# The low half of the second key group's weights, formed on VectorE instead of GpSimd

### Which function is being tuned?

```python
h = _rmsnorm(hstream, norm_mix_g)           # 16 meta tokens + 512 tokens, D = 1024
proj = h @ w_in                             # dq | dk | dv | fq | fk | fv | forget | gates, 512 columns a group
dk = _rope(_rmsnorm(dk, diff_knorm_g), T)   # first key group (with rotation)
fk = _rmsnorm(fk, fox_knorm_g)              # second key group (without)
od = attention(dq, dk, dv) ; of = attention(fq, fk, fv, log_decay=cum)
merged = g_a * (y_a @ w_branch_diff) + g_b * (y_b @ w_branch_fox)
x = x + merged @ w_out
x = x + _peer(_rmsnorm(x, norm_ffn_g))      # top 16 experts of 8 heads for each token, gathered rows u and v
```

### What was edited?

DVE forms the low half of group 1's weights, at the places in `order` where ACT forms the high half, and signals it on the semaphore `first_split`. POOL forms those of groups 2 and 3 only; it converts the attention masks ahead of them.

```diff
@@ the matmuls of a key or value item @@
                     if i == 0 and k % 2 == 0:
-                        pe.wait_ge(s["w_split"], 4 * (g - 1) + k // 2 + 1)
+                        if g == 1:
+                            pe.wait_ge(s["first_split"], KD + k // 2 + 1)
+                        else:
+                            pe.wait_ge(s["w_split"], 4 * (g - 2) + k // 2 + 1)
@@ DVE, split @@
                     tt(chunk_lo[0][:, k, :], chunk[0][:, k, :], w_hi[0][:, k, :].bitcast(F32), ALU.subtract).then_inc(s["first_split"], 1)
+                elif g == 1:
+                    ks = slice(2 * k, 2 * k + 2)
+                    dve.wait_ge(s["w_high"], KD + k + 1)
+                    tt(chunk_lo[1][:, ks, :], chunk[1][:, ks, :], w_hi[1][:, ks, :].bitcast(F32), ALU.subtract).then_inc(s["first_split"], 1)
@@ POOL @@
-            for n in range(4, 16):
+            pool.wait_ge(late_in, 16 * 3)
+            nc.gpsimd.tensor_copy(mask_bf[:, :, :].rearrange("p b k -> p (b k)"), mask_stage).then_inc(s["cleared"], 1)
+            for n in range(8, 16):
                 slot, k = (n // 4) % 2, slice(2 * (n % 4), 2 * (n % 4) + 2)
                 pool.wait_ge(s["w_high"], KD + n - 3)
                 nc.gpsimd.tensor_tensor(chunk_lo[slot][:, k, :], chunk[slot][:, k, :], w_hi[slot][:, k, :].bitcast(F32),
                                         ALU.subtract).then_inc(s["w_split"], 1)
-                if n == 7:
-                    pool.wait_ge(late_in, 16 * 3)
-                    nc.gpsimd.tensor_copy(mask_bf[:, :, :].rearrange("p b k -> p (b k)"), mask_stage).then_inc(s["cleared"], 1)
```

### What did one profiled run look like?

How to read it: one execution, slowest core, us unless ns; L and a number is a source line. 1 busy time by engine, 2 the same in 40 slices (tenths; PEclk the granted TensorE clock), 3 DMA queues, 4 the chain that set the end, 5 groups by cost and what they waited for, 6 DMA issues and landing times.

```text
span 420.5 us, 4036 instructions; the slowest of 8 cores (409.8 to 420.5 us)
## 1 busy us (share of the span) xinstructions
PE 312.8 (74%) x1388; PEld 158.9 (38%) x1388; DVE 237.7 (57%) x568; ACT 109.1 (26%) x230; POOL 115.3 (27%) x103
## 2 busy tenths in 40 slices
PE   6894799999999999986975556535646565664665
PEld 5783688668848875522533101000100010100100
DVE  2627987337663231321497988778855446545454
ACT  3654345424742224420124030002100000000000
POOL 1016414310522000000174345724443334333000
PEclk9999699999999999998599667958665556556556
DMA  7999980199009959999779999999999999999992
GB/s 164 307 247 254 332 295 6 39 252 298 13 1 249 319 180 258 310 342 286 273 244 312 337 337 343 337 345 341 340 323 343 334 342 337 345 338 340 334 340 109
DMA packets 32842, 114.01 MB, mean 271 GB/s; under 512 B 3621, under 2 KB 4645, under 8 KB 24629
## 3 DMA queue, kind: packets, MB, share of 16 engines
q0 software_dynamic: 9360, 67.11, 47.0%
q1 hardware_dynamic: 23461, 46.63, 37.2%
HBM read 113.48 MB, written 0.26 MB: 270 GB/s over the span
## 4 chain that ended last, share of the span: by engine, by line
PE 39%; DMA 36%; DVE 11%; SPq 5%; issue 3%; ACT 3%; POOL 1%; DVEq 0%
DMA ring<-uv,idx 29%; PE PS L470 9%; PE PS L419 5%; PE PS L421 5%; PE PS L420 5%; DMA pq_chunk<-w_pq 4%; PE PS L683 4%; DVE dot_junk L1233 3%; DMA wf<-w_in 3%; PE PS L521 2%; SPq L342 2%; DVE sq L1012 1%; PE PS L416 1%; POOL ring L1310 1%; PE PS L417 1%
## 5 line engine op out<-in xcount | busy, mean ns | idle before, releaser
L683 PE MATMUL PS<-ring,diag 128*64 128x512 f32 x256 | 107.9, 949 | 81.3 <-DVE diag L1222 81.3
L1310 POOL DMA_INDIRECT ring<-uv,idx x63 | 73.0, 1159 | 175.4 <-PE PS L683 88.6
L1233 DVE CUSTOM_DVE_ANT_0 dot_junk<-ring,h2dup 128x1024 f32<-128x1024 f32 x64 | 78.3, 1223 | 46.6 <-DMA ring<-uv,idx 46.6
L683 PEld LDWEIGHTS PS<-ring,diag 128*64 128x64 f32 x256 | 17.5, 187 | 170.3 <-DVE diag L1222 166.1
L898 ACT ACTIVATE act<-dots 128x1 f32<-128x1 f32 x64 | 13.0, 203 | 162.9 <-DVE dots L1233 162.9
L419 PE MATMUL PS<-w_hi,h_hi 128*128 128x512 f32 x128 | 51.3, 401 | 3.7 <-DVE chunk_lo L953 3.7
L421 PE MATMUL PS<-chunk_lo,h_hi 128*128 128x512 f32 x128 | 50.0, 390 | 0.0
L420 PE MATMUL PS<-w_hi,h_lo 128*128 128x512 f32 x128 | 49.9, 390 | 0.0
L1269 POOL TENSOR_TENSOR chunk_lo<-chunk,w_hi 128x1024 fp32r<-128x1024 f32 x12 | 31.8, 2659 | 55.8 <-ACT w_hi L710 55.8
L1222 DVE TENSOR_SCALAR diag<-stack,act,gate 128x64 f32<-128x64 f32 x64 | 27.2, 424 | 16.4 <-ACT act L898 16.3
L419 PEld LDWEIGHTS PS<-w_hi,h_hi 128*128 128x128 f32 x128 | 24.0, 188 | 9.3 <-issue 4.6
(11 more groups left out here) (219 smaller groups left out, 355.1 us busy)
## 6 DMA issues: line engine op xcount, KB each, us to landing
chunk<-w_in SPq DMA_DIRECT2D x18, 1024.0 KB, 13.8
pq_chunk<-w_pq SPq DMA_DIRECT2D x8, 1024.0 KB, 17.1
out_chunk<-w_out SPq DMA_DIRECT2D x4, 1024.0 KB, 16.7
xT<-x_t SPq DMA_DIRECT2D x8, 256.0 KB, 7.6
chunk<-w_in SPq DMA_DIRECT2D x8, 256.0 KB, 7.8
xin<-x SPq DMA_DIRECT2D x4, 512.0 KB, 12.0
chunk<-w_bf SPq DMA_DIRECT2D x2, 1024.0 KB, 15.5
chunk<-w_bd SPq DMA_DIRECT2D x2, 1024.0 KB, 8.2
```

What stands on the lines that cost most here:

```text
L683: ins = mm(PS[h * OWN:(h + 1) * OWN, 5 * W:6 * W], diag[:, j % 4, :], ring[j % RING][:, D + h * W:D + (h + 1) * W], start=(j == 0), stop=( ...
L1233: nc.vector.tensor_tensor_reduce(out=dot_junk, in0=ring[j % RING][:, 0:D], in1=h2dup, scale=1.0, scalar=0.0, op0=ALU.mult, op1=ALU.add, ac ...
L1310: nc.gpsimd.indirect_dma_start(ring[j % RING], None, uv, bass.IndirectOffsetOnAxis(ap=idx[:, j:j + 1], axis=0)).then_inc(gathered[j % RING ...
```

### What were the times without the change?

| | us |
|---|---|
| median of 3 runs (lowest, highest) | 421.69 (420.75, 422.7) |
| the profiled execution, own time | 422.35 |
| its span, slowest core (all cores) | 420.5 (409.8 to 420.5) |
| PE busy | 312.8 (74%) |
| DVE busy | 237.7 (57%) |
| ACT busy | 109.1 (26%) |
| POOL busy | 115.3 (27%) |
| POOL splits, line 1269, x12 | 31.8, 2.659 each |
| PE waiting for `heads` from DVE, in all | 6.8, in 2 waits, the longest 5.4 |
| chain that ended last | PE 39%, DMA 36%, DVE 11% |

### What was expected?

TensorE waiting for DVE's normalised keys from 36 to 52 us was taken as the bound; removing POOL delays and adding 5.2 us to DVE gives a 4.7 us lead, 4.2 net: 417.5 us, between 415.3 and 420.3.

### Faster or slower?

Change in run time: -1.3%.

The changed kernel took 416.4 us (median of 10 runs). The ratio to the kernel before is 0.9867, with a 95% interval of 0.9842 to 0.9893; on the 421.69 us of before that is 5.6 us less (4.5 to 6.7).

A forecast was written before the change was run, and what follows sets the result against it.

The forecast's parts named there:

- POOL's four splits: Two POOL blocks of 5.10 and 5.13 us delay DVE's products, about 4.1 us a block; the change removes both.
- The sum along the chain: Forecast times of first, second and third heads: 39.0, 46.0 and 53.0 us, with four DVE subtractions of 1.3 us each.
- First heads: First normalised keys from DVE, for which TensorE waits: end at about 39.0 us instead of 43.0.
- the third heads: Third normalised keys from DVE: come 7.0 us after the second, at 53.0, where TensorE had transposed them at 57.6.
- The lead: TensorE is 4.7 us ahead at the third heads, and this goes through to the expert stage; 4.2 us counted net.
- Its clock probably stays up: TensorE, idle 1.3 us instead of 5.4 before the first heads, probably keeps its clock, granted 0.50 between 44 and 48 us before.
- The half us held back for POOL's next block: A POOL block of the value groups near 62 us may take back up to 1 us; 4.2 us counted net.
- DVE was slow for a reason of its own: Rival: the added 5.2 us only lengthen DVE's full queue, third heads at 61 us, kernel 425.3 us; no separate chance given.
- the clock was the gain: Rival from a follow-up experiment: much of the gain is TensorE's clock staying up, 418 to 419 us; no chance given.

### Why was the prediction right, and where it missed?

**The cause.** The forecast was that DVE's chain sets the time between 36 and 52 us, that it is slow because POOL's four splits hold up DVE's two-input products, and that the loss is worth more than the splits themselves cost DVE. That is shown, and it is the cause of the gain: POOL's reading of SBUF no longer holds DVE up ahead of the transposes that TensorE waits for. The stretch from the end of TensorE's forget-gate logits to its third transposes of keys went from 19.2 us in the kernel before to 14.9 and 14.2 in two traces of the changed one (means of eight cores). With POOL made to do four subtractions of the same size beside the changed kernel, whose results nothing reads, the ratio to before went from 0.9873 to 1.0108, and the stretch from 14.2 to 23.9 us. With POOL made to fill memory for as long, reading nothing, the stretch took 14.4 us and DVE's products kept their time. And the loss is the larger one: with the low half formed by nobody, neither POOL nor DVE, the stretch took 11.2 us, so that POOL's reads had cost it about 8.0 us and DVE's own splits cost 3.0. The Trainium skill states it this way, in SBUF — State Buffer, section Who interferes with whom: "A DVE instruction with two SBUF inputs contends with a GpSimd instruction that reads SBUF, not with one that only writes it". Both traces agree: a pair of products of 0.75 us took 5.04 us beside POOL's subtractions and 0.75 us beside its fills.

**The sum along the chain.** First heads were forecast at about 39.0 us, and their transposes came at 39.15; the second at 46.0, with transposes at 45.70; the third heads at 53.0 and came at 52.19 (51.50 + 0.69, the last product), with their transposes at 53.29. That the last one lies so close to 53.0 is in part luck: DVE was 0.8 us earlier than forecast, and TensorE, which the forecast had waiting for them, came 1.1 us behind them. A split on DVE was estimated at 1.3 us and took 1.217. The lead was written as 4.7 us, where 57.6 less 53.0 is 4.6. The price of DVE's added work was in this sum too, and most of it reached the stretch: 3.0 us of 4 x 1.217 = 4.9.

**"Its clock probably stays up" failed.** TensorE waited only 1.27 and 2.25 us, but its granted clock was 0.78 and 0.79 of full speed from 44 to 52 us on the slowest core: part of that time at 1.2 GHz, the rest at 2.4. TensorE and not DVE was therefore the last to arrive at the third transposes. With filler matmuls (into a bank that nobody reads) in the two waits of the changed kernel, the third transposes came 14.3 to 14.4 us behind the logits in place of 15.3 to 15.5 on six cores each, 1.0 us earlier. What decides whether the clock falls is not shown. In the same trace another core waited just as long, 1.26 and 2.24 us, and kept a clock of 1.00 (its rows are the first two); so did one that didn't wait for the first heads and waited 2.04 us for the second (the last two):

```profile
44.00:48.00 4.00, 2.90 (x15) 2.50 (x16) 3.88 (x5) 0.71 (x3) 0.00 (x0) 1.00 1.04 362
48.00:52.00 4.00, 3.56 (x18) 2.67 (x17) 3.58 (x8) 1.31 (x3) 0.00 (x0) 1.00 0.97 295
...
44.00:48.00 4.00, 3.62 (x18) 3.08 (x19) 3.60 (x6) 0.77 (x3) 0.00 (x0) 1.00 0.99 315
48.00:52.00 4.00, 3.59 (x19) 2.74 (x18) 3.53 (x8) 1.09 (x4) 0.00 (x0) 1.00 0.93 301
```

**The half us held back for POOL's next block was not needed.** The forecast took 4.2 us of the lead of 4.7, as a POOL block near 62 us might take back up to 1. The first split of the value groups did meet DVE, in this pair of rows of the changed kernel, and cost DVE 2.1 us (products of this size took 0.68 us without POOL):

```profile
61.45 2.40 POOL L1278 TENSOR_TENSOR chunk_lo<-chunk,w_hi 128x1024 fp32r<-128x1024 f32 x1 [3.69 <-ACT w_hi L713]
...
61.62 2.77 DVE L1022 TENSOR_TENSOR heads<-heads,sq 16x512 f32<-16x512 f32 x1
```

But TensorE never waited from 52 to 130 us, and the way from the third transposes to the query's matmuls took 60.1 us before and after. Off the critical path the same delay costs nothing.

**The size.** Forecast were 417.5 us, a gain of 4.2 us; measured were 416.4 us and a gain of 5.6 (4.5 to 6.7), so the sum was a little short. It was taken from the slowest core; from the slowest core before to the slowest after, the stretch shrank by 4.5 us (19.87 to 15.42). In the mean of the eight cores it shrank by 4.2 us in one trace of the change (19.2 to 14.9) and by 5.0 in another (14.2). That covers most of the gain. The last 0.6 to 1.4 us of the middle value are not located: the way from the query's matmuls to the first gather differs by up to 7 us from core to core of one kernel, and the interval reaches down to 4.5.

**The rivals.** That DVE was slow for a reason of its own, which would have given 425.3 us, is excluded: its products of 2.89 us took 0.75 with POOL idle and 5.04 with POOL reading again. That the clock was the gain is excluded too: in the kernel before, with filler matmuls that kept the clock between 44 and 48 us at 1.00 on six of the eight cores, the slowest among them, where it had been 0.50 to 0.65 on seven, the time stayed at 0.9982 (0.9957 to 1.0008) of before. Its slow matmuls were followed by a wait for DVE, of 1.42 us on the slowest core, which ended when DVE was done whatever TensorE's speed.

### What carries over to other kernels?

Where an operation of a fixed size takes several times as long as its like elsewhere, look at what the neighbouring engine does at that moment; here POOL's reads cost DVE about 2 us for each POOL operation of 2.5 us, which is more than the 1.2 us that DVE needs to do that operation itself. So work that seems free on an idle POOL is to be priced by the two-input work of DVE beside it, and taken back where DVE is on the critical path; an equal split that stayed on POOL cost DVE 2.1 us, and TensorE waited for nothing behind it. A slow clock is worth mending only if TensorE, and not another engine, is the one that arrives last.

### What did the runs show of the hardware?

POOL and DVE took turns operation by operation. A POOL block of two subtractions held up two DVE products, each until about 0.3 us behind the end of one POOL operation, and no more: with POOL's subtractions for nobody, a pair that came behind the block's start took 5.04 us, against 0.75 alone. POOL lost little to them: 2.52 to 2.72 us each in that run, 2.37 to 2.40 us for most of the splits of the value groups. It lost more to other work of DVE: two splits at 109.75 us in the kernel before took 3.3 us each.

It isn't only products of two tensors. In the kernel before, with POOL reading from 71.22 to 73.62 us, DVE's sum and its reciprocal kept their time, and a scaling of 128x8, which has one tensor and takes 0.23 us elsewhere, ended with POOL's operation at 73.65:

```profile
71.22 2.40 POOL L1269 TENSOR_TENSOR chunk_lo<-chunk,w_hi 128x1024 fp32r<-128x1024 f32 x1 [2.94 <-ACT w_hi L710]
71.76 0.69 DVE L981 TENSOR_REDUCE ss<-squares 128x8 f32<-128x512 f32 x1 [0.77 <-ACT squares L775]
...
72.81 0.20 DVE L983 RECIPROCAL rstd<-std 128x8 f32<-128x8 f32 x1 [0.37 <-ACT std L714]
73.05 0.60 DVE L985 TENSOR_SCALAR rstd<-rstd 128x8 f32<-128x8 f32 x1
```

The Trainium skill, in SBUF — State Buffer, section Who interferes with whom, counts such a scaling (`tensor_scalar`) among the operations that can take both ports and says that a sum (`tensor_reduce`) never contends; the rows agree with both.
